# Hybrid decoder step: the second set of merging weights is asked for in tick 1, behind the returning key weights

### What does this kernel compute?

```python
D_MODEL, ATT_WIDTH, CONV_CH = 1024, 512, 512
PEER_HEADS, N_KEYS, HALF_KEY, TOPK = 8, 128, 128, 16

def layer(h, ...):
    q, k, v, logf, glu, ga, gc = in_projection(h, g_mix, w_in, b_f)    # splits of rmsnorm(h) @ w_in
    att = attend(q, k, v, logf) @ w_att_proj
    conv = conv_branch(glu_ext, w_dw, b_dw, ln_g, ln_b, w_conv_proj)   # ends in y @ w_conv_proj
    merged = jax.nn.sigmoid(ga) * att + jax.nn.sigmoid(gc) * conv
    h = h + merged @ w_out
    h = h + peer(rmsnorm(h, g_ffn), w_pq, sub_keys, exp_u, exp_v)
    h = h + (p_i @ w_ple) * jax.nn.sigmoid(rmsnorm(h, g_ple) @ w_ple_gate)
    ...

def peer_block(xb):                                                    # 128 tokens
    q = (xb @ w_pq).reshape(128, PEER_HEADS, 2, HALF_KEY)
    s = jnp.einsum('thpd,pnd->thpn', q, sub_keys)
    sv, si = lax.top_k(s, TOPK)
    comb = (sv[:, :, 0, :, None] + sv[:, :, 1, None, :]).reshape(128, PEER_HEADS, TOPK * TOPK)
    cidx = (si[:, :, 0, :, None] * N_KEYS + si[:, :, 1, None, :]).reshape(128, PEER_HEADS, TOPK * TOPK)
    tv, ti = lax.top_k(comb, TOPK)
    eidx = jnp.take_along_axis(cidx, ti, axis=-1)
    g = jax.nn.softmax(tv, axis=-1)
    a = jax.nn.gelu(jnp.einsum('td,thkd->thk', xb, exp_u[eidx]), approximate=False)
    return jnp.einsum('thk,thkd->td', g * a, exp_v[eidx])
```

### What does the change do?

Set 1 of the merging weights is no longer asked for ahead of the loop over ticks. It is asked for in the loop's tick 1, after the key weights of group 3 and the scores of unit 4. Nothing else changes.

```diff
             load_late_w(0)
-            load_late_w(1)
             for n in range(LAST + 1):
                 for q in (2, 3):
                     if n == q - 2:
                         load_first_keys(q)
                 if n + 3 < NUNIT:
                     load_scores(n + 3)
+                if n == 1:
+                    load_late_w(1)
                 for t in range(NT):
                     if n == PH * t + 1:
                         load_x(t + 1)
```

### What did one profiled run look like?

The page is one execution under the profiler, slowest core; times in us unless marked ns, Lnnn a source line. Parts: engine busy times, 40 slices in busy tenths (PEclk is TensorE's granted clock), DMA queues, the critical chain, the costliest instruction groups (busy, mean ns, idle before and its releaser), DMA issues.

```text
span 4351.3 us, 41460 instructions
## 1 busy us (share of the span) xinstructions
PE 2584.5 (59%) x12341; PEld 1280.0 (29%) x12341; DVE 2406.3 (55%) x7829; ACT 737.2 (17%) x1258; POOL 2149.7 (49%) x2210
## 2 busy tenths in 40 slices
PE   6982988977869966567743434343343343344466
PEld 5981645536645632222210101010010010010012
DVE  3012565532258976566655766666666767666301
ACT  2011634521112211011102101011010111111001
POOL 2310000004024566566766676767767767667672
PEclk9995999898989988788866656565665566656588
DMA  4106777576297999899999999999999999999993
GB/s 133 44 23 179 253 266 250 188 270 186 91 322 285 326 394 408 336 411 409 405 402 405 355 409 388 409 390 409 409 392 403 408 392 396 409 387 399 392 409 153
DMA packets 525240, 1402.88 MB, mean 322 GB/s; under 512 B 53007, under 2 KB 166344, under 8 KB 523734
## 3 DMA queue, kind: packets, MB, share of 16 engines
q0 software_dynamic: 304416, 1108.48, 64.8%
q1 hardware_dynamic: 215806, 283.16, 20.0%
q10 hardware_dynamic: 4800, 8.65, 0.5%
HBM read 1355.89 MB, written 44.63 MB: 322 GB/s over the span
## 4 chain that ended last, share of the span: by engine, by line
DMA 26%; POOL 16%; PE 10%; DVE 9%; issue 9%; SPq 1%; ACT 0%; DVEq 0%; POOLq 0%; PEldq 0%
DMA exp_U<-in_exp_u,exp_idx 12%; DMA exp_V<-in_exp_v,exp_idxT 12%; POOL exp_V L1907 8%; POOL exp_U L1890 8%; PE exp_ps_y L2033 5%; DVE exp_U L2314 5%; PE exp_ps_w L2065 2%; DVE exp_picked L2300 1%; DMA exp_U<-in_exp_v,exp_idxT 1%; PE exp_ps_w L1943 1%; POOL exp_U L1907 1%; SPq L1805 1%; PE exp_ps_w L1953 1%; DMA keys_wk<-key_weights 1%; DVE exp_si L2264 0%
## 5 line engine op out<-in xcount | busy, mean ns | idle before, releaser
L2314 DVE CUSTOM_DVE_ANT_0 exp_U<-exp_ps_x,exp_U 128x1024 f32<-128x1024 f32 x1056 | 1259.5, 1222 | 771.5 <-DMA exp_U<-in_exp_u,exp_idx 770.8
L2033 PE MATMUL exp_ps_y<-exp_V,exp_spread 128*32 128x512 f32 x3968 | 797.2, 944 | 1353.8 <-DMA exp_V<-in_exp_v,exp_idxT 1353.3
L1890 POOL DMA_INDIRECT exp_U<-in_exp_u,exp_idx x1056 | 1003.3, 950 | 520.0 <-DVE exp_dots L2314 258.1
L1907 POOL DMA_INDIRECT exp_V<-in_exp_v,exp_idxT x992 | 944.0, 952 | 496.0 <-issue 264.4
L2033 PEld LDWEIGHTS exp_ps_y<-exp_V,exp_spread 128*32 128x32 f32 x3968 | 156.8, 147 | 1931.5 <-issue 1930.6
L1325 POOL CAST first_w_high<-first_gate_w 128x1024 fp32r<-128x1024 f32 x16 | 17.0, 1062 | 661.9 <-DMA first_gate_w<-in_w_in 627.1
L2300 DVE SCALAR_TENSOR_TENSOR exp_picked<-exp_iota,exp_tif,exp_cidx 128x70 f32<-128x70 f32 x1056 | 230.1, 287 | 2.3
L822 PE MATMUL att_ps_x<-all_ident,att_pages 128*128 128x128 f32 x1024 | 142.4, 283 | 55.0 <-DMA att_pages<-in_cache_k 50.5
L1943 PE MATMUL exp_ps_w<-exp_late_keys,exp_late_u 128*128 128x512 f32 (+1 forms) x384 | 174.7, 608 | 0.0
L985 ACT ACTIVATE att_kT<-att_ps_x 128x512 f32<-128x512 f32 x256 | 140.0, 599 | 194.6 <-PE att_ps_x L822 194.5
L335 PE MATMUL inproj_ps_b<-inproj_x_high,inproj_w_high 128*128 128x352 f32 x480 | 157.5, 328 | 17.9 <-POOL inproj_w_low L324 17.9
(11 more groups left out here) (325 smaller groups left out, 3892.5 us busy)
## 6 DMA issues: line engine op xcount, KB each, us to landing
att_pages<-in_cache_k SPq DMA_DIRECT2D x256, 256.0 KB, 3.8
att_pages<-in_cache_v SPq DMA_DIRECT2D x256, 256.0 KB, 5.1
exp_U<-in_exp_u,exp_idx POOLq DMA_INDIRECT x1056, 9.0
exp_V<-in_exp_v,exp_idxT POOLq DMA_INDIRECT x992, 9.0
inproj_w<-in_w_in SPq DMA_DIRECT2D x20, 512.0 KB, 4.0
first_gate_w<-in_w_in SPq DMA_DIRECT2D x16, 512.0 KB, 5.7
keys_w<-in_w_pq SPq DMA_DIRECT2D x16, 512.0 KB, 7.0
key_weights<-keys_wk SPq DMA_DIRECT2D x4, 2048.0 KB, 8.5
```

The lines of the kernel that those rows point to most:

```text
L1890: pool.indirect_dma_start(U[:, r % NU, :], None, io["exp_u"][0], bass.IndirectOffsetOnAxis(idx[:, tile_of(n) % 2, h * TOPK + k:h * TOPK + ...
L1907: pool.indirect_dma_start(ring[:, at, :], None, io["exp_v"][0], bass.IndirectOffsetOnAxis(idxT[:, t % 2, token:token + 1], 0))\
L2033: x = pe.matmul(yb[f][g * NS:(g + 1) * NS, :], spread4[:, g, m, :], ring[:, at, f * 512:(f + 1) * 512], start=m == 0, stop=final, skip_gro ...
L2314: dve.tensor_tensor_reduce(out=row, in0=xb[:, :], in1=row, scale=1.0, scalar=0.0, op0=ALU.mult, op1=ALU.add, accum_out=dots[:, n % 2, k:k ...
```

### How long did it take before?

| what | value |
|---|---|
| time, median of 3 runs | 4361.41 us (4353.93 to 4361.58) |
| profiled execution | 4353.03 us, span 4351.3 us |
| TensorE busy | 2584.5 us (59%) |
| VectorE busy | 2406.3 us (55%) |
| GpSimd busy | 2149.7 us (49%) |
| ScalarE busy | 737.2 us (17%) |
| DMA, mean over the span | 322 GB/s, 1402.88 MB in all |
| chain that ended last | DMA 26%, POOL 16%, PE 10%, DVE 9%, issue 9% |

### Did it help?

The kernel needs nearly the same time, 0.31% less.

| | before | after |
|---|---|---|
| time, median of 7 runs each | 4359.77 us (4353.93 to 4361.89) | 4344.75 us (4338.79 to 4347.75) |
| profiled execution, span | 4351.3 us | 4338.3 us |
| VectorE busy | 2406.3 us | 2407.8 us |
| TensorE busy | 2584.5 us | 2585.1 us |

The ratio is 0.9969, with a 95% interval of 0.9959 to 0.9979: the kernel became faster by 0.31%, some 13.5 us (9 to 18). The busy times of the engines hardly differ; waits went away.

The account below looks back on a forecast made before the run. At the expert stage's head, one hardware DMA queue that SyncE fills in program order was taken to bound the kernel. About 9 us, between floor 3.8 and ceiling 12.5, gave 4361.4 - 9.4 = 4352 us, range 4345 to 4361.

Parts of the forecast that it names:

- so both should move together: Head of expert stage: TensorE's 34.4 us wait for keys and VectorE's 16.4 us for scores end with the same queue.
- A gain of 9.4 us: Whole kernel: about 9 us taken between floor and ceiling, 4361.4 - 9.4 = 4352 us; faster by over 0.2% given 0.50.
- The upper bound: Key weights of group 2: asked for 1276.81 - 1264.30 = 12.5 us earlier and landing as much earlier; the gain's ceiling.
- The lower bound: DMA engines full until 1304 us: if gathers take the freed room first, only 1.57 MB / 409 GB/s = 3.8 us saved.
- and these follow TensorE: VectorE's further 10.8 us of waits (8.6 and 2.2), for TensorE's merging products a little later, follow TensorE.
- should cost nothing: The moved set goes where DMA share is 0.76, first needed after 1372 us, so it costs nothing.
- is carried to the end: After the head, VectorE is nearly always busy and gathers fill the DMA engines, so the gain lasts to the end.
- The way to slower: Third tick: set lands too late, holding up TensorE's merging by the gain and 10 us more; 4371 us, slower given 0.06.

### Why was the prediction right, and where its bounds were wrong?

The main cause is the order of one queue at the head of the expert stage. SyncE asked for set 1 of the merging weights from 1264.30 to 1276.81 us, and behind it stood two small things that two engines were waiting for: the key weights of group 2 for TensorE (34.4 us of wait) and the scores of unit 3 for VectorE (16.4 us). With both moved ahead of the set, TensorE's wait is 9.7 us, VectorE's wait for these scores is gone, and the stage runs 10.0 us shorter from its first score job to the end. Both are needed: with the scores alone ahead the kernel was at 1.0011 of its time, with the keys alone at 0.9996 (0.9984 to 1.0007), with both at 0.9981 even when set 1 followed at once in the same busy stretch, and with the set in tick 1 at 0.9969. With the keys alone ahead the scores came later than before, and the pick that needs them 2.7 us later, so up to some 4 us may belong to the keys; that is an estimate.

The order cost so much because it let the keys and the scores meet a burst of gathers. With the old order kept and the gathers held back until the keys had landed, the stage ran 7.2 us shorter in the one execution taken.

- The keys' and the scores' stalls end with the same queue, "so both should move together". Right, and more than a remark: because TensorE and VectorE hand work to each other in tick 2, letting one go only moved the wait. With the keys alone early, TensorE waited 16.4 us for VectorE; with the scores alone early, VectorE waited 18.7 us for TensorE's merging pieces.

- A gain of 9.4 us, to 4352 us, in a range of 4345 to 4361. The size was right for the stage: 10.4 us by tick 2, 10.0 us at the end. That it came so near was in part luck: it was picked between two bounds, of 3.8 and 12.5 us, and neither describes what happened. TensorE was let go 24.7 us earlier, twice the upper bound, and lost much of that again to waits that the sum did not have. The measured 13.5 us (9 to 18) are more; in the profiled executions the stage also began 3.0 us earlier, in a part of the program that the change leaves alone, and that start lay between 1222.0 and 1235.9 us in six profiles. By the ratio the 4361.4 us become 4347.9 us, inside the range; the raw median of 4344.75 us is just under its low end. The yardstick itself moves as much: the median of before was 4361.41 us in 3 runs, 4359.77 in 7 and 4354.25 in another 25.

- The upper bound: the key weights are asked for 12.5 us earlier "and land as much earlier". This step failed. They landed 24.7 us earlier by the stage's own clock (1303.52 less 1227.70, against 1275.85 less 1224.69). The request was 11.9 us earlier by that clock, and the transfer itself took 13.9 us instead of 26.7. Before, the request, at 1276.81 us, fell into a burst of 16 gathers that GpSimd had begun at 1269.88 us, about one every 1.25 us; after, at 1261.89 us, it came 4 us ahead of that burst. The burst's first and last gather before, and its first after:

```profile
1269.88 0.94 POOL L1890 DMA_INDIRECT exp_U<-in_exp_u,exp_idx  x1 [9.39 <-DVE exp_dots L2314]
...
1288.93 0.94 POOL L1890 DMA_INDIRECT exp_U<-in_exp_u,exp_idx  x1 [0.59 <-DVE exp_dots L2314]
```
```profile
1266.01 0.94 POOL L1891 DMA_INDIRECT exp_U<-in_exp_u,exp_idx  x1 [9.40 <-DVE exp_dots L2315]
```

With the old order and those gathers held back, the keys landed 9.3 us after the request. The Trainium skill says in "DMA: Bandwidth & Descriptors", section "Queues, rings and completion order", that each DMA engine takes turns between the queues that have work for it. The 26.7 and 9.3 us with and without the burst of gathers, which goes through another queue than SyncE's, agree with it.

- The lower bound: "if the gathers take the freed room first, only the set's own bytes are saved", 3.8 us. As a reason this was beside the point. With set 1 kept in the stretch where the DMA engines are full, behind keys and scores, nearly all of the gain was there (136.0 us to the request for set 2, against 136.2 with the change and 146.6 before). What counted was who was served first, not how many bytes.

- VectorE's other 10.8 us of wait are for TensorE's merging products, "and these follow TensorE". Half right. TensorE came 24.7 us earlier and lost 11.0 us of it waiting for VectorE ahead of its third merging piece, and VectorE then waited 8.2 us for the fourth. The two are tied in a loop there, and after the change VectorE sets when it begins: its pick of unit 3 could start only when the 16 dot products of unit 0 were done. It started 66.8 us after the first score job, 77.4 before: 10.6 us earlier, and not 24.7. VectorE's waits for gathered rows grew from 2.2 to 11.1 us, 7.8 of them while the two groups of keys were coming in (until 1283.7 us) and 3.3 from 1310 to 1322 us, where set 1 was (until 1320.8 us). That the keys and the set held up these rows is read from the times alone; no run shows it apart. So VectorE's pace is why 24.7 us for TensorE became 10 us for the kernel.

- The set "should cost nothing" where it goes. Right for TensorE: set 1 was asked for from 1300.78 us on, and none of TensorE's waits from 1262 to 1400 us is for it. For VectorE it is not shown, as some of its new waits for rows (3.3 us, from 1310 to 1322 us) fall mostly into the time in which the set was coming in.

- The gain made here "is carried to the end". Right: 10.4 us by tick 2 were 10.0 us at the end, and after 1500 us VectorE's waits for rows were 767.5 us against 768.6. One of the reasons given does not hold, that VectorE is nearly always busy afterwards: from 1500 to 4340 us before it was busy for 61% of the time. The other does: the DMA engines' share was 0.99 there.

- The way to slower, with the set too late for the third tick, did not happen: the last of the set landed at 1320.8 us, and TensorE came to it only at 1360.7 us.

### What carries over to other kernels?

Read a shared queue by who waits for what stands in it, and put what is used last at its end, even where the queue is full anyway: the order alone was worth some 8 us here (4 to 13) with no byte taken out of the busy stretch. When two engines stall on the same queue and then feed each other, release both; here, releasing either one alone moved the wait and gained nothing that could be measured. Before reordering, look for what else runs at the same time: holding back the gathers gave much the same gain in one execution. A bound on how much earlier a transfer lands has to count what runs beside it at the new time as well as what stands ahead of it in its own queue.

### What did the runs show of the hardware that was not expected?

The same transfer of 2 MB took 26.7 us from request to landing when it was asked for within a burst of gathers, 13.9 us when it was asked for 4 us ahead of the burst, and 9.3 us with the gathers held. The other kernels agree: 27.8 us within the burst with the scores alone moved ahead, 12.4 us ahead of it (by 0.9 us) with the keys alone moved ahead. Holding gathers for it did not slow the kernel in the one execution seen (3116.4 us from the first job to the end, 3123.6 before).

A wait also left a mark on TensorE's clock. After its 11.0 us of idling the third merging piece's first 16 matmuls took 7.26 us, the same 16 after steady work 4.68 us. From 1337.7 to 1341.0 us, right behind the wait, the granted clock was 0.50, the lower of its two levels (1.2 GHz), and from 1343 us on it was 1.00 (2.4 GHz). The windows of the kernel after show a mean of 0.64 over the first 8 us and then 1.00:

```profile
1337.00:1345.00 8.00, 7.29 (x17) 4.72 (x18) 7.90 (x16) 0.00 (x0) 5.46 (x6) 0.64 0.95 327
1345.00:1380.00 35.00, 35.00 (x117) 21.96 (x116) 26.17 (x102) 9.13 (x14) 13.21 (x14) 1.00 0.77 260
```
